# Two transformer blocks in one launch: the norm's factor of the expert layer moves from the activations to the key scores, and the second token tile's preparation is placed anew

## The chip, the core and the metric

The kernel runs on one core of a Trainium2 chip, as one launch. The time is the device time of that launch in microseconds (us). Three runs of the kernel before gave a median of 2097.45 us (2091.12 to 2101.03). A difference of about 0.5%, some 10.5 us, is what a measurement of this kernel can tell from no change.

The core has five engines with their own instruction queues: TensorE (PE, matrix products and transposes), VectorE (DVE), ScalarE (ACT), GpSimd (POOL) and SyncE (SP). Each works through its queue in order. Data moves on 16 DMA engines, which all queues share; here SP's queue (q1) issues plain transfers and POOL's queue (q0) issues indirect ones, the gathers.

## The reference, cut to what matters

Two blocks follow each other on 256 tokens of width 1024. The first is an attention mixer with a feed-forward layer that retrieves experts by product keys (PEER), the second a recurrent mixer with 16 large experts. The change is in the first block, at its feed-forward norm and the retrieval behind it.

```python
h = h + hybrid_mixer(rmsnorm(h, norm_mix), ...)             # attention, ends with merged @ w_out
h = h + peer_ffn(rmsnorm(h, norm_ffn), wq, subkeys, u, v)

def rmsnorm(x, g):
    return x * rsqrt(mean(x * x, -1) + 1e-6) * g

def peer_ffn(h, wq, subkeys, u, v):                          # h is the normalised input
    q = (h @ wq).reshape(T, 8, 2, 128)                       # 8 heads, two half queries
    s = einsum('thpd,hpnd->thpn', q, subkeys)                # 128 key scores for each half
    s1, i1 = top_k(s[:, :, 0], 16)
    s2, i2 = top_k(s[:, :, 1], 16)
    cand = s1[..., :, None] + s2[..., None, :]               # 256 sums
    top_s, pos = top_k(cand, 16)                             # 16 experts of 16384 for each token and head
    w = softmax(top_s)
    act = gelu(einsum('cd,chkd->chk', h, u[idx]))            # dot product with each expert's row of u
    return einsum('chk,chkd->cd', w * act, v[idx])           # weighted sum of its rows of v
```

The norm multiplies a token's whole row by one number, and the scores are linear in that row. So the number may as well be multiplied into the scores. The dot products with `u` need the normalised row itself.

## The kernel before, in words

The 256 tokens stand as two tiles (t = 0 and 1) of 128 tokens, one token to a partition. Eight heads on two tiles make 16 units, and a unit has 16 picks, one expert for each token. So there are 256 picks. One pick is one indirect DMA of 1 MB (`indirect_dma_start`, line 1109): 128 rows of 8 KB, an expert's row of u beside its row of v. A gather lands in one of a few slots in SBUF. The first twelve picks rotate through six slots; later more slots open. A slot is free again when PE has used it.

For each pick DVE makes the dot product with u (`dots`, line 1921), ACT makes gelu and a diagonal matrix of coefficients (`coefficients`, lines 1642 and 1649), and PE multiplies this matrix with the v half and adds it up in PSUM (`picks`, line 1224). Picks are worked on in groups of two at the start (group 0 holds picks 0 and 1, group 8 holds picks 16 and 17). Four picks make a "quad" j, which is the loop index in the programs.

The numbers of the experts must be known before a unit's gathers can start. For unit 0 (tile 0, head 0) the chain is: output projection of the mixer (`project`, L1147, eight pieces), residual on DVE (L1807), squares on ACT, mean on DVE, root on ACT, reciprocal and scaling on DVE (`scale`, L1818 and L1821), transposes on PE (L1156), evacuation to `hT` by ACT (L1519) and DVE (L1826) with the norm's gain, queries (L1167), scores (L1174), evacuation by ACT (L1528), then on DVE the top 16 of each half, of the sums, and the experts' numbers (lines 1847 to 1889, `first_level`, `pairs`, `places`, `experts_of`), a small product on PE that lays them out (`place_numbers`, L1246) and a cast (`keep_numbers`, L1894).

The dot products need tile 0's normalised rows in another layout, every row on 32 partitions' worth of places. DVE writes the rows (`token_row`, L1840), and SP copies them within SBUF by 16 DMAs of 128 KB (L1066). The first dot product waits for all 16 (`first_rows`). In SP's program these copies stand behind a wait for `up_ps` 5 and two weight loads, because the loads overwrite the weights that `up(1, 0)` reads.

While the gathers of tile 0 run, the rest of tile 1 is still to be made: its branch products (`up(1, c)`, L1136), merging on DVE (L1799), its projection, residual, norm, transposes, evacuation, and the split of both tiles' `hT` into a high and a low part (`parts_high` L1543, `parts_low` L1831). The queries of heads 2 to 7 are made for both tiles at once from these parts (`queries`, L1199), with weights split likewise (`split_high` L1549, `split_low` L1837). All this is written by hand into the four programs at the end of `merge_and_peer`, between the groups' dot products, coefficients and picks. No scheduler moves it.

POOL waits, before each gather, for its unit's numbers (`idx_ready`) and for its slot (`slot_free`, counted by the groups that PE has finished). The table of slots is not touched by the change, nor is SP's or POOL's program.

## Time and profile before

| | us |
|---|---|
| median of three runs | 2097.45 |
| the profiled execution's own time | 2095.53 |
| its span, first to last instruction | 2093.7 |
| PE busy | 1397.8 (67%) |
| DVE busy | 755.2 (36%) |
| ACT busy | 420.2 (20%) |
| POOL busy | 414.5 (20%) |

HBM is read at 352 GB/s over the span. The slices of the page, each some 52 us, show the stages: the first mixer up to about 204 us, the step to the expert layer and the gathers from about 204 to 950 us, the second mixer, and from about 1150 us the large experts, where the DMA engines are full to the end. The gathers also fill the DMA engines, except at their start.

A window row gives, for a stretch, the busy time of each engine, the granted clock of TensorE (1.00 is 2.4 GHz, 0.50 is 1.2 GHz), the DMA engines' busy share and the rate. A timeline row gives start, duration, engine, line, operation and, in brackets, how long the engine stood idle before it and what released it.

### The profile page before, as it was taken

To read this page: it belongs to the slowest core of one execution; us is meant where nothing else is said; L and a number is where in the kernel's file an instruction comes from. 1 tells how busy PE (TensorE), PEld (TensorE's weight loads), DVE (VectorE), ACT (ScalarE), POOL (GpSimd) and SP (SyncE) were. 2 spreads that over 40 slices of the span, in tenths; PEclk is the share of its full clock that TensorE was granted. 3 is DMA by queue.
4 is the path that set the end of the run, shared out by engine and by line. 5 is a ranking of instruction groups with operands and counts; after the bars stand their busy time and mean duration, and the time that the engine had idled before them with its cause. 6 is when DMAs were issued, how large, how long until landed. Compare 5 with 4: busy or idle time off the path is not lost. (4 is left out here: it accounts for less than half of the span.)

```text
span 2093.7 us, 24408 instructions
## 1 busy us (share of the span) xinstructions
PE 1397.8 (67%) x9449; PEld 628.2 (30%) x9449; DVE 755.2 (36%) x1686; ACT 420.2 (20%) x1004; POOL 414.5 (20%) x353
## 2 busy tenths in 40 slices
PE   7998967655443433358988977666666666667665
PEld 7887934222000100006887311011111111011111
DVE  4565466777777776656553100000000000000001
ACT  4456132222222211216532100000000000000001
POOL 0141023535444444434540000000000000000000
PEclk9998978877675555679999887777777777877786
DMA  7534579999999999996225899999999999999997
GB/s 268 180 123 143 163 288 361 419 419 420 408 419 421 420 420 420 420 381 256 72 92 239 333 420 420 420 420 421 421 421 421 420 421 420 421 421 421 420 420 315
DMA packets 110711, 739.43 MB, mean 353 GB/s; under 512 B 13472, under 2 KB 14752, under 8 KB 26656
## 3 DMA queue, kind: packets, MB, share of 16 engines
q1 hardware_dynamic: 73472, 469.71, 55.6%
q0 software_dynamic: 36864, 268.45, 31.1%
q8 instruction: 58, 0.95, 0.2%
q14 instruction: 29, 0.24, 0.0%
q10 hardware_dynamic: 288, 0.08, 0.0%
HBM read 735.05 MB, written 1.05 MB: 352 GB/s over the span
## 5 line engine op out<-in xcount | busy, mean ns | idle before, releaser
L2802 PE MATMUL ps<-arena,xe 128*32 128x512 f32 x2016 | 367.9, 823 | 186.4 <-DMA arena<-in_experts_in 185.6
L1224 PE MATMUL ps<-arena 128*32 128x512 f32 x768 | 248.2, 958 | 297.6 <-ACT arena L1649 297.6
L2976 DVE TENSOR_TENSOR low<-low,ps 128x512 f32<-128x512 f32 x16 | 11.0, 688 | 880.1 <-PE ps L2802 880.1
L1109 POOL DMA_INDIRECT arena<-in_peer,arena x192 | 222.2, 1157 | 392.5 <-PE ps L1224 274.0
L1921 DVE CUSTOM_DVE_ANT_0 arena<-arena 128x1024 f32<-128x1024 f32 x192 | 232.9, 1223 | 117.4 <-DMA arena<-in_peer,arena 116.7
L2830 PE MATMUL ps<-arena,hT 128*32 128x512 f32 x1024 | 164.9, 748 | 77.7 <-DMA arena<-in_experts_down 66.2
L3008 POOL TENSOR_TENSOR low<-h,hT 128x512 f32<-128x512 f32 x2 | 2.5, 1264 | 997.3 <-DVE h L2992 997.3
L2802 PEld LDWEIGHTS ps<-arena,xe 128*32 128x32 f32 x2016 | 47.7, 124 | 493.5 <-DMA arena<-in_experts_in 464.0
L1224 PEld LDWEIGHTS ps<-arena 128*32 128x32 f32 x768 | 41.1, 147 | 424.5 <-ACT arena L1649 345.6
L1642 ACT ACTIVATE arena<-arena 128x4 f32<-128x4 f32 (+2 forms) x81 | 16.6, 204 | 470.8 <-DVE arena L1921 470.7
L1224 PE MATMUL ps<-peer_slot,arena 128*32 128x512 f32 x100 | 79.6, 943 | 16.6 <-ACT arena L1649 16.6
L2830 PEld LDWEIGHTS ps<-arena,hT 128*32 128x32 f32 x1024 | 26.2, 123 | 200.1 <-DMA arena<-in_experts_down 158.7
L1224 PE MATMUL ps<-ring,arena 128*32 128x512 f32 x112 | 59.0, 1014 | 33.3 <-ACT arena L1649 33.3
L2819 PE MATMUL ps<-low,og 128*128 128x512 f32 x128 | 72.3, 692 | 11.5 <-ACT low L2890 11.5
L2890 ACT ACTIVATE low<-ps 128x512 f32<-128x512 f32 x32 | 19.1, 597 | 262.3 <-PE ps L2830 262.3
L2887 ACT ACTIVATE hT<-ps 128x512 f32<-128x512 f32 x16 | 9.5, 596 | 306.5 <-PE ps L2809 306.5
L2882 ACT ACTIVATE low<-ps 128x512 f32<-128x512 f32 x16 | 9.6, 597 | 281.6 <-PE ps L2802 281.6
L1279 PE MATMUL ps<-first_h_parts,first_w_parts 128*128 128x256 f32 x480 | 64.1, 293 | 2.5 <-ACT first_h_parts L1579 1.9
L1649 ACT ACTIVATE arena<-arena 128x32 f32<-128x32 f32 x256 | 63.1, 311 | 7.9 <-DVE arena L1909 0.4
L1279 PEld LDWEIGHTS ps<-first_h_parts,first_w_parts 128*128 128x128 f32 x480 | 60.6, 197 | 7.6 <-issue 3.4
L1117 POOL TENSOR_TENSOR first_w_parts<-arena,first_w_parts 128x512 fp32r<-128x512 f32 x36 | 49.2, 1385 | 61.0 <-ACT first_w_parts L1586 60.5
L513 PE MATMUL ps<-first_h_parts,first_w_parts 128*128 128x256 f32 x384 | 50.9, 290 | 3.1 <-POOL first_w_parts L481 2.2
(478 smaller groups left out, 2034.0 us busy)
## 6 DMA issues: line engine op xcount, KB each, us to landing
arena<-in_experts_in SPq DMA_DIRECT2D x252, 1024.0 KB, 26.9
arena<-in_experts_down SPq DMA_DIRECT2D x128, 1024.0 KB, 26.9
ring<-in_stream SPq DMA_DIRECT2D x38, 512.0 KB, 4.4
arena<-in_stream SPq DMA_DIRECT2D x32, 512.0 KB, 3.7
arena<-in_stream SPq DMA_DIRECT2D x14, 1024.0 KB, 8.8
first_out_w<-in_stream SPq DMA_DIRECT2D x8, 512.0 KB, 7.0
arena<-in_peer,arena POOLq DMA_INDIRECT x192, 15.1
arena<-arena SPq DMA_DIRECT2D x16, 128.0 KB, 2.4
```

The lines of the kernel that those rows point to most:

```text
L513: last = nc.tensor.matmul(ps[:, 7, (u % 2) * S:(u % 2 + 1) * S], w[:, k, :], T.parts[:, x, k, :], start=(k == 0 and m == 0), stop=(k == KB ...
L1109: nc.gpsimd.indirect_dma_start(slot(n), None, A["peer"], bass.IndirectOffsetOnAxis(ap=idx[:, u % 3, k:k + 1], axis=0)).then_inc(landed[pla ...
L1117: nc.gpsimd.tensor_tensor(low, half_raw(u, hk), high.bitcast(F32), ALU.subtract).then_inc(f_low, 1)
L1224: last = nc.tensor.matmul(ps[32 * g:32 * (g + 1), 4 + 2 * t + half, :], diag[:, n % DIAGS, :], slot(n)[:, D + half * BANK:D + (half + 1) * ...
L1279: last = nc.tensor.matmul(ps[:, n % 4, half * S:(half + 1) * S], w[:, k, :], T.parts[:, x, k, :], start=(k == 0 and m == 0), stop=(k == KB ...
L1642: nc.scalar.activation(act_out[:, u % 2, some], act_in[:, u % 2, some], ACT.Gelu).then_inc(gelu_done, 1)
L1649: nc.scalar.activation(diag[:, n % DIAGS, :], shares[:, u % 2, n % TOPK, :], ACT.Copy, scale=act_out[:, u % 2, n % TOPK:n % TOPK + 1]).the ...
L1921: nc.vector.tensor_tensor_reduce(slot(n)[:, 0:D], slot(n)[:, 0:D], rows_at[n // FIRST][:, n % G, :], 1.0, 0.0, ALU.mult, ALU.add, act_in[: ...
L2802: last = nc.tensor.matmul(ps[32 * j:32 * (j + 1), 4 + r // KB, :], xe[:, k, :], w[:, j * BANK:(j + 1) * BANK], start=(k == 0), stop=(k == ...
L2819: last = nc.tensor.matmul(ps[:, 2 * t + half, :], og[:, t * P:(t + 1) * P], yb[:, half * BANK:(half + 1) * BANK], start=opening, stop=clos ...
L2830: last = nc.tensor.matmul(ps[32 * j:32 * (j + 1), 6 + half, :], hidT[:, i, 32 * j:32 * (j + 1)], w[:, j, :], start=(i == 0), stop=(i == 3) ...
L2890: nc.scalar.activation(yb[:, half * BANK:(half + 1) * BANK], ps[:, 6 + half, :], ACT.Copy).then_inc(y_ready, 1)
```

## The change

The transposes take the plain sum `h` and no longer wait for the norm. The reciprocal root, one number for each token, is multiplied in when ACT evacuates the key scores. `scale` becomes `invert`, which makes only the reciprocal. In PE's program `up(1, 0)` moves behind the first two heads' scores, the tile 0 transposes move into the projection, the tile 1 transposes move up behind group 3, and `queries(4)`, `queries(5)`, `place_shares(1)` and `scores(2)` are placed anew. In DVE's and ACT's programs the tile 1 steps change places with dot products and coefficients. `keep_scores` writes each tile by its own instruction.

```diff
-            def transposes(t):
-                for b in range(2):
-                    pe.wait_ge(scaled, 2 * t + b + 1)
+            def transposes(t, sides=range(2)):
+                for b in sides:
+                    pe.wait_ge(res_done, 2 * t + b + 1)
...
-            project(0)
-            up(1, 0, 0)
-            up(1, 0, 1)
-            transposes(0)
+            project(0, range(6))
+            transposes(0, range(1))
+            project(0, range(6, 8))
+            transposes(0, range(1, 2))
             pe.wait_ge(wq_loaded, 64)
             first_queries(0)
...
             first_scores(1)
+            up(1, 0, 0)
+            up(1, 0, 1)
             up(1, 1, 0)
+            place_numbers(0)
             up(1, 1, 1)
             up(1, 2, 0)
-            place_numbers(0)
...
             picks(1, slice(1, 2))
+            transposes(1)
             for j in range(2, QUADS):
                 if j == 2:
-                    picks(2, slice(0, 1))
-                    transposes(1)
-                    place_shares(1)
-                    picks(2, slice(1, 2))
+                    picks(2)
+                    pe.wait_ge(h_low, 2)
+                    queries(4)
                 elif j == 3:
                     picks(3, slice(0, 1))
-                    pe.wait_ge(h_low, 2)
-                    queries(4)
+                    place_shares(1)
                     queries(5)
                     picks(3, slice(1, 2))
+                elif j == 4:
+                    picks(4, slice(0, 1))
+                    scores(2)
+                    picks(4, slice(1, 2))
...
             def first_keep_scores(hd):
                 act.wait_ge(sc_ps, hd + 1)
+                act.wait_ge(rstd, 1)
-                                     ACT.Copy).then_inc(sc_sb, 1)
+                                     ACT.Copy, scale=ssq[:, 10:11]).then_inc(sc_sb, 1)
...
-            squares(1, 0)
             coefficients(2)
-            squares(1, 1)
-            root(1)
+            coefficients(3)
             act.wait_ge(out_ps, 2 * NT)
-            split_high(4)
-            coefficients(3)
-            weights(1)
             parts_high(0)
-            split_high(5)
-            coefficients(4)
             evacuate(1)
             parts_high(1)
+            split_high(4)
+            coefficients(4)
+            squares(1, 0)
+            squares(1, 1)
+            split_high(5)
             coefficients(5)
+            weights(1)
+            root(1)
+            coefficients(6)
+            coefficients(7)
...
-            def scale(t):
+            def invert(t):
                 dve.wait_ge(root_done, t + 1)
-                link(nc.vector.reciprocal(ssq[:, 10 + t:11 + t], ssq[:, 8 + t:9 + t]))
-                for b in range(2):
-                    cols = slice(b * BANK, (b + 1) * BANK)
-                    nc.vector.tensor_scalar(xs[:, t, cols], h[:, t, cols], ssq[:, 10 + t:11 + t], None, ALU.mult).then_inc(scaled, 1)
+                nc.vector.reciprocal(ssq[:, 10 + t:11 + t], ssq[:, 8 + t:9 + t]).then_inc(rstd, 1)
+                dve.wait_ge(rstd, t + 1)
...
             residual(0, 1)
+            evacuate(0)
             mean(0)
-            scale(0)
-            evacuate(0)
+            invert(0)
...
             experts_of(1)
             residual(1, 1)
+            keep_numbers(1)
+            parts_low(0)
+            dots(4)
+            evacuate(1)
+            parts_low(1)
+            split_low(4)
+            dots(5)
             mean(1)
-            keep_numbers(1)
-            scale(1)
-            split_low(4)
-            dots(4)
+            split_low(5)
             share_out(1)
-            evacuate(1)
-            split_low(5)
-            parts_low(0)
-            dots(5)
-            parts_low(1)
+            invert(1)
+            dots(6)
+            dots(7)
+            keep_shares(1)
```

The first place is PE between tile 0's projection (L1147) and the first heads' queries (L1167) and scores (L1174); L1136 is a branch product of tile 1 (16 products are one `up(1, c)`), L1156 a transpose, L1246 the layout of unit 0's numbers.

```order
-L1147 MATMUL ps<-first_out_w,arena 128x128 x64
-L1136 MATMUL ps<-arena,ring 128x128 x16
-L1156 MATMUL ps<-ident,arena 128x128 x8
+L1147 MATMUL ps<-first_out_w,arena 128x128 x48
+L1156 MATMUL ps<-ident,h 128x128 x4
+L1147 MATMUL ps<-first_out_w,arena 128x128 x16
+L1156 MATMUL ps<-ident,h 128x128 x4
 L1167 MATMUL ps<-hT,arena 128x128 x16
 L1174 MATMUL ps<-arena 128x128 x2
 L1167 MATMUL ps<-hT,arena 128x128 x16
 L1174 MATMUL ps<-arena 128x128 x2
```

`up(1, 0)` no longer stands ahead of the transposes, and half of the transposes stands two pieces before the projection's end. Its place is now behind the last row shown; SP's copies of tile 0's rows wait for it.

The second place is DVE from unit 1's numbers on, first before the change: L1807 is the residual, L1821 the scaling, L1921 a dot product, L1826 the evacuation of tile 1, L1837 and L1831 low parts.

```order
245 L1807 TENSOR_TENSOR h<-h,ps 128x512
248 L1894 CAST arena<-ps 128x16
250 L1821 TENSOR_SCALAR arena<-h,ffn_ss 128x512 x2
251 L1837 TENSOR_TENSOR first_w_parts<-ring,first_w_parts 128x1024
252 L1921 ISA arena<-arena 128x1024
254 L1921 ISA peer_slot,arena<-peer_slot,arena 128x1024
258 L1826 TENSOR_SCALAR hT<-ps,gains 128x128 x4
260 L1831 TENSOR_TENSOR first_h_parts<-hT,first_h_parts 128x8x128
261 L1921 ISA arena<-arena 128x1024
```

And after the change, where the same lines are L1818 (residual), L1903 (cast), L1840 (low part of `hT`), L1930 (dot product), L1835 (evacuation), L1846 (low part of weights) and L1829 (reciprocal):

```order
244 L1818 TENSOR_TENSOR h<-h,ps 128x512
245 L1903 CAST arena<-ps 128x16
246 L1840 TENSOR_TENSOR first_h_parts<-hT,first_h_parts 128x8x128
247 L1930 ISA arena<-arena 128x1024
251 L1835 TENSOR_SCALAR hT<-ps,gains 128x128 x4
252 L1840 TENSOR_TENSOR first_h_parts<-hT,first_h_parts 128x8x128
253 L1846 TENSOR_TENSOR first_w_parts<-ring,first_w_parts 128x1024
254 L1930 ISA arena<-arena 128x1024
263 L1829 RECIPROCAL ffn_ss<-ffn_ss 128x1
```

Group 4's dot products (247) still stand before the evacuation and group 5's (254) behind it and both low parts; the norm's reciprocal (263) now stands behind group 5.

## Rows read from the trace of the kernel before

**Rows 1.** The page: 40 slices of some 52 us, and the last chain.

```profile
GB/s 268 180 123 143 163 288 361 419 419 420 408 419 421 420 420 420 420 381 256 72 92 239 333 420 420 420 420 421 421 421 421 420 421 420 421 421 421 420 420 315
...
SPq 24%; DMA 14%; PE 5%; issue 2%; DVE 0%; ACT 0%; ACTq 0%; DVEq 0%
```

**Rows 2.** Windows: length, busy PE, PEld, DVE, ACT, POOL; PEclk, DMA share, GB/s.

```profile
245.00:250.00 5.00, 4.53 (x41) 4.34 (x40) 4.73 (x26) 1.43 (x3) 0.00 (x0) 1.00 0.80 183
...
270.00:280.00 10.00, 8.59 (x59) 5.35 (x58) 8.64 (x25) 2.09 (x8) 4.31 (x4) 1.00 0.96 358
280.00:290.00 10.00, 3.78 (x40) 3.48 (x38) 6.19 (x15) 3.92 (x6) 1.87 (x2) 0.78 0.90 376
290.00:300.00 10.00, 6.53 (x16) 1.11 (x16) 3.26 (x7) 6.85 (x13) 1.87 (x2) 0.50 0.32 106
300.00:310.00 10.00, 3.56 (x20) 1.92 (x20) 7.34 (x13) 2.93 (x8) 1.88 (x2) 0.67 0.84 316
310.00:320.00 10.00, 9.60 (x56) 5.63 (x53) 5.21 (x10) 2.53 (x7) 5.11 (x5) 0.86 0.37 126
```

**Rows 3.** Timeline of PE, from tile 0's projection to its first queries.

```profile
219.00 14.74 PE L1147 MATMUL ps<-first_out_w,arena 128*128 128x128 f32 x128
...
233.58 3.74 PE L1136 MATMUL ps<-arena,ring 128*128 128x128 f32 x32
237.16 1.04 PE L1156 MATMUL ps<-ident,arena 128*128 128x128 f32 x8
239.08 3.81 PE L1167 MATMUL ps<-hT,arena 128*128 128x128 f32 x32 [0.89 <-ACT hT L1519]
```

**Rows 4.** Timeline of DVE: tile 0's norm, first dot product, tile 1's residual and evacuation.

```profile
235.97 0.88 DVE L1821 TENSOR_SCALAR arena<-h,ffn_ss 128x512 f32<-128x512 f32 x2
...
261.87 1.23 DVE L1921 CUSTOM_DVE_ANT_0 arena<-arena 128x1024 f32<-128x1024 f32 x1 [0.57 <-DMA arena<-in_peer,arena]
...
285.32 0.68 DVE L1807 TENSOR_TENSOR h<-h,ps 128x512 f32<-128x512 f32 x1
...
302.66 1.12 DVE L1826 TENSOR_SCALAR hT<-ps,gains 128x128 f32<-128x128 f32 x4 [9.13 <-PE ps L1156]
```

**Rows 5.** Timeline of SP's queue: weight loads (L83), then row copies (L1066).

```profile
237.35 0.80 SPq L83 DMA_DIRECT2D ring<-in_stream x2
240.82 10.89 SPq L1066 DMA_DIRECT2D arena<-arena  x16
```

**Rows 6.** Issue to landing: row copies, loads issued at 252.5 to 252.9, at 315.5 to 318.4.

```profile
DMA to landing us min/median/max: 2.4/2.4/3.5
...
DMA to landing us min/median/max: 3.7/4.2/4.6
...
DMA to landing us min/median/max: 9.4/9.8/10.3
```

**Rows 7.** Timeline of POOL: the first gather, the seventh, the seventeenth.

```profile
254.97 1.15 POOL L1109 DMA_INDIRECT arena<-in_peer,arena  x1 [76.10 <-DVE arena L1894]
...
269.10 1.92 POOL L1109 DMA_INDIRECT arena<-in_peer,arena  x1 [6.78 <-PE ps L1224]
...
313.67 1.79 POOL L1109 DMA_INDIRECT arena<-in_peer,arena  x1 [10.49 <-PE ps L1224]
```

**Rows 8.** Timeline of PE: group 3, tile 1's transposes, groups 5 and 6.

```profile
291.35 3.63 PE L1224 MATMUL ps<-arena 128*32 128x512 f32 x8 [5.63 <-ACT arena L1649]
...
300.65 1.97 PE L1156 MATMUL ps<-ident,arena 128*128 128x128 f32 x8
...
309.26 3.63 PE L1224 MATMUL ps<-arena 128*32 128x512 f32 x8 [6.44 <-ACT arena L1649]
313.28 1.91 PE L1224 MATMUL ps<-arena 128*32 128x512 f32 x8 [0.40 <-ACT arena L1649]
```

**Rows 9.** Timeline of ACT: tile 1's evacuation, the high part of a tile.

```profile
301.81 1.14 ACT L1519 ACTIVATE hT<-ps,gains 128x128 f32<-128x128 f32 x4 [4.76 <-PE ps L1156]
303.88 1.06 ACT L1543 ACTIVATE first_h_parts<-hT 128x1024 fp32r<-128x1024 f32 x1 [0.93 <-DVE hT L1826]
```

More of the change, by code:

```diff
@@ L1007, in merge_and_peer @@
         "no_ready", "no_ps", "share_ready", "share_ps", "shares", "row_ps", "row_kept", "first_rows"))
-    squares_done, mean_done, root_done, scaled, bank_ready, h_act, h_dve, h_high, h_low = (sem(f"ffn_{n}") for n in (
-        "squares", "mean", "root", "scaled", "bank_ready", "h_act", "h_dve", "h_high", "h_low"))
+    squares_done, mean_done, root_done, rstd, bank_ready, h_act, h_dve, h_high, h_low = (sem(f"ffn_{n}") for n in (
+        "squares", "mean", "root", "rstd", "bank_ready", "h_act", "h_dve", "h_high", "h_low"))
     q0_ps, w_high, w_low, unit_done, q_sb = (sem(f"ffn_{n}") for n in ("q0_ps", "w_high", "w_low", "unit_done", "q_sb"))
@@ L1150, in project @@
                         last.then_inc(out_ps, 1)
-            def transposes(t):
-                for b in range(2):
-                    pe.wait_ge(scaled, 2 * t + b + 1)
+            def transposes(t, sides=range(2)):
+                for b in sides:
+                    pe.wait_ge(res_done, 2 * t + b + 1)
                     for k in range(4):
-                        last = nc.tensor.transpose(ps[:, 2 * t + b, k * P:(k + 1) * P], xs[:, t, (4 * b + k) * P:(4 * b + k + 1) * P],
+                        last = nc.tensor.transpose(ps[:, 2 * t + b, k * P:(k + 1) * P], h[:, t, (4 * b + k) * P:(4 * b + k + 1) * P],
                                                    ident[:, :])
@@ L1438, in _ @@
                 if j == 4:
-                    scores(2)
                     queries(6)
@@ L1537, in second_keep_scores @@
                 nc.scalar.activation(sc[:, 1, 2 * hd:2 * hd + 2, :], ps[:, 2 + hd, 0:2 * NKEYS].rearrange("p (c k) -> p c k", c=2),
-                                     ACT.Copy).then_inc(sc_sb, 1)
+                                     ACT.Copy, scale=ssq[:, 11:12]).then_inc(sc_sb, 1)
             def parts_high(t):
@@ L1556, in keep_scores @@
                 act.wait_ge(sc_ps, hd + 1 if hd < 4 else hd + 3)
-                nc.scalar.activation(sc[:, :, 2 * hd:2 * hd + 2, :], ps[:, 2 + hd % 2, :].rearrange("p (t c k) -> p t c k", t=NT, c=2),
-                                     ACT.Copy).then_inc(sc_sb, 1)
+                if hd == 2:
+                    act.wait_ge(rstd, 2)
+                for t in range(NT):
+                    last = nc.scalar.activation(sc[:, t, 2 * hd:2 * hd + 2, :], ps[:, 2 + hd % 2, 2 * t * NKEYS:2 * (t + 1) * NKEYS].rearrange("p (c k) -> p c k", c=2),
+                                                ACT.Copy, scale=ssq[:, 10 + t:11 + t])
+                last.then_inc(sc_sb, 1)
             def weights(u):
@@ L1669, in _ @@
             coefficients(1)
-            squares(1, 0)
             coefficients(2)
-            squares(1, 1)
-            root(1)
+            coefficients(3)
             act.wait_ge(out_ps, 2 * NT)
-            split_high(4)
-            coefficients(3)
-            weights(1)
             parts_high(0)
-            split_high(5)
-            coefficients(4)
             evacuate(1)
             parts_high(1)
-            coefficients(5)
-            for j in range(3, QUADS):
+            split_high(4)
[3 more added lines that the diff above has]
+            split_high(5)
+            coefficients(5)
+            weights(1)
+            root(1)
+            coefficients(6)
+            coefficients(7)
+            split_high(6)
+            keep_queries(2)
+            split_high(7)
+            for j in range(4, QUADS):
                 for i in of_quad(j):
                     coefficients(i)
-                if j == 3:
-                    split_high(6)
-                    keep_queries(2)
-                    split_high(7)
+                    if i == of_quad(4)[0]:
+                        keep_scores(2)
                 if j == 4:
-                    keep_scores(2)
                     second_keep_queries(0)
@@ L2052, in _ @@
             residual(0, 1)
+            evacuate(0)
             mean(0)
-            scale(0)
-            evacuate(0)
+            invert(0)
             dve.wait_ge(peer_consts, 32)
-            dve.wait_ge(h_act, 4)
-            dve.wait_ge(h_dve, 4)
             token_row(0)
-            merge(1, 0)
             nc.vector.reduce_sum(stacked[:, :], ident[:, :].rearrange("p (g r) -> p r g", g=4), AX.X)
@@ L2066, in _ @@
             share_out(0)
-            for c in range(1, 4):
+            for c in range(4):
                 merge(1, c)
@@ L2097, in _ @@
                     choose_at.setdefault(at, []).append((i, u))
-            for j in range(3, QUADS):
-                if j == 3:
-                    keep_shares(1)
+            for j in range(4, QUADS):
                 for n, i in enumerate(of_quad(j)):
```

2 lines of the change are left out of this document (1 added, 1 removed).

## The prediction

> **What bounds the kernel now.** I read the page first [rows 1]. Its slices show two long stretches in which the DMA engines move about 420 GB/s without a gap: the gathers (slices 8 to 17, from some 366 us on) and the large experts at the end. The chain that ended last is SP's queue and the expert loads, so the end only moves if the expert stage starts earlier. That stage follows the second mixer, which follows the last gather. The gathers are a stream of fixed size, 256 MB. So the change is worth what it does to the point at which the stream becomes full, and nothing else: the slices before the full ones hold 288 and 361 GB/s.
>
> Next I read the windows over that start [rows 2]. Against 421 GB/s the five windows from 270 to 320 us lose 1.5, 1.1, 7.5, 2.5 and 7.0 us, together 19.6 us. So the hole lies at 290 to 320 us. What ends last there is read from the timelines. POOL stands before the seventeenth gather for 10.49 us until PE has finished a group [rows 7]; that group is group 5, which ran only at 309.26 [rows 8]. DVE had waited 9.13 us for tile 1's transposes [rows 4], and PE had reached these at 300.65, behind groups 3 and 4 [rows 8]. Group 5's dot products stood on DVE behind the evacuation, a low part of weights and one of `hT`. So tile 1's preparation does hold up the dot products, as a wait of the whole stream. The first gather starts at 254.97 [rows 7], also behind a chain: tile 0's norm, transposes, queries, scores and choice.
>
> **The change part by part. First, tile 0's chain to the first gather.** The two scalings of 0.88 us go [rows 4]. Alone that gives little: they end at 236.85, and PE was busy with `up(1, 0)` until 237.16 anyway [rows 3]. What counts is that `up(1, 0)` (3.74 us) moves away and half of the transposes comes early. The projection's 128 rows take 14.74 us, so six of eight pieces end at 230.05, half the transposes add 0.52, the last two pieces 3.69: 234.3. Residual (0.68), the other transposes (0.52) and DVE's evacuation (1.12, as in [rows 4]) bring 236.8. The first half of the queries needs only ACT's half, which was evacuated long before, and runs in that time from 235.6 to 237.5; the second half ends at 239.4. Before, the queries ended at 239.08 + 3.81 = 242.9 [rows 3], so this is 3.5 us earlier. Squares, root and reciprocal lie beside these queries, so the factor is there when the scores are. From there on the chain is the same, except that `place_numbers(0)` stands behind three halves of `up`, which costs some 0.2. The first gather issues at 254.97 - 3.3 = 251.7.
>
> **Second, the copies of tile 0's rows.** SP's program is unchanged, and in it the 16 copies stand behind a wait for `up(1, 0)`. Before, this product ended at 237.3 and SP issued two loads at 237.35, then the copies from 240.82, for 10.89 us [rows 5]. Now `up(1, 0)` runs behind the second head's scores. These end, 3.5 us earlier than before, at about 245.4, so it ends at about 249.1, the loads go out until 249.9 and the copies until 260.8. With 2.4 us to land [rows 6] that is 263.2 at the best, where it was 254.1. `token_row` itself is made earlier; this does not help. The first dot product, at 261.87 before [rows 4], now waits for the copies, and behind it on DVE's queue stand `keep_shares(0)`, the whole choice of unit 1, and every later dot product.
>
> The copies also no longer have the DMA engines to themselves. Before, they ran ahead of the first gather and kept the engines 0.80 busy for 10.89 us [rows 2, 5], about 8.7 us of DMA time. Now some 13 of 16 are still to be moved when the gathers' bytes begin (about 252.8), that is 7 us. A 512 KB load beside gathers took 9.4 to 10.3 us from issue to landing, against 3.7 to 4.6 alone [rows 6]. So from both sides: the copies land at 263.2 if gathers do not hold them up, and at 252.8 + 15 + 7 + 2.4 = 277 if all six first gathers (15 us, at 2.5 each) go ahead of them. The load's row shows a stretch of 2.0 (9.4 to 4.6) to 2.8 (10.3 to 3.7), and 7 us stretched so, with the landing, give 269 to 275. I take 270, near the end that the smaller stretch gives, because the last of the six gathers are issued late and leave gaps.
>
> The Trainium skill, "DMA: Bandwidth & Descriptors", section "Queues, rings and completion order", says that each DMA engine takes turns between the queues that have work, packet by packet. By that rule nothing lets the late copies go first, and with equal turns 7 us become 14 and the copies land at 269; this speaks against the change. The trace agrees as far as its row goes, and goes beyond it at the row's upper end, 275, which would cost 5 us more.
>
> For the stream the copies cost 7 us of its time less the 3.3 us of the earlier start: the sixth gather lands at about 278 instead of 274.4 (261.87 + 5 x 2.5). The seventh gather followed the first dot product by 7.2 us (269.10 [rows 7] less 261.87), so it comes at 277. The stream runs nearly dry there, no more.
>
> **Third, tile 1's chain.** I add it up from the first dot product at 270. Before, from there to the end of unit 1's numbers, where the residual of tile 1 starts (285.32 [rows 4]), it took 23.5 us, of which DVE stood still at most 5.2 (1.4 and 3.8 in two windows [rows 2]). With the gathers now landed I take off 4: 289.5. The residual, the numbers and group 3 (1.91 us, or 3.63 at the clock's lower level [rows 8]) bring 293. Now tile 1's transposes follow at once (1.04 [rows 3]), ACT's evacuation (1.14), the high part of tile 1 and one of weights (1.06 each) [rows 9], and group 4's coefficients (0.7): group 4 runs at about 298.5. Beside it DVE makes the two low parts and group 5's dot products (four passes of 1.2): these end at 301, coefficients and picks bring 305. Some ten handovers between engines lie in this chain; rows of this kind show 0.25 to 0.93 us of idle time for one ([rows 3, 4, 8, 9], the short ones), which adds 4: 309. The seventeenth gather, freed by group 5, issues at 309 instead of 313.67.
>
> So the first dot product comes 8 us later, and the hole behind it is 12.7 us shorter. Group 5 to the gathers is the last wait of the hole; from there the stream was full, and behind it the order of later steps is nearly the same (`keep_scores` in two instructions instead of one costs ACT some 0.2 us six times, beside a stream that DMA bounds; one table load on ACT goes). I take a gain of 4.5 us.
>
> The sum is made against the profiled execution, 2095.5: 2091. This execution lies 1.9 us below the median of the runs, 2097.45. On the median's scale the forecast is 2093.
>
> **The rivals.** (a) The hole closes almost whole: the copies land at 263 to 265, DVE starts 2 us later instead of 8, and group 5 comes at 303. For it: before, the copies were paced by SP's issue, 0.68 us each, and left the engines a fifth of their time [rows 2, 5]. Against it: the load's landing time beside gathers [rows 6]. The seventeenth gather comes 313.67 - 303 = 10.7 us earlier, and the two windows before 290 may give back up to 2.6: 2097.45 - 12 = 2085.
>
> (b) Slower: the wait for the copies takes the place of the one removed. If the six gathers go first, the copies land at 277, 7 us behind my value; PE stands idle from the third piece of tile 1's projection (about 266) until 279, and the groups behind it run at the granted 0.50 instead of 1.00, as groups 3 and 5 did, for 1.7 us more each [rows 2, 8]. Group 5 is then done at 309 + 7 + 3 x 1.7 = 321, 7.5 us later than before, and two more such groups bring 11 us: 2108. It decides as soon as the copies land behind about 274. For it: nothing in SP's program was moved along. Against it: POOL takes over 1 us to issue a gather [rows 7], so the queue of gathers is not full at once.
>
> (c) No effect: the gain is made, and given back where unit 2 is chosen. Its scores, ACT's evacuations and PE's second queries stand in the same order on three engines behind group 8 as before, and if they, and not group 5, set when the stream is full, nothing is left of 4.5 us. For it: the page's slice from 314 to 366 us still holds only 361 GB/s, so something was lost behind the hole too [rows 1]. Against it: these steps follow tile 1's transposes and move with them. 2097.
>
> **How the numbers follow.** My forecast (2087 to 2100) has 0.42, (a) 0.22, (b) 0.16, (c) 0.20. The range to hold 8 in 10 goes from 2081, inside (a), to 2108, at (b). About 0.5%, 10.5 us, is what a measurement can tell from no change: faster means below 2087, slower above 2108. Faster takes eight tenths of (a) and a little over a tenth of the forecast: 0.18 + 0.06 = 0.24. Slower takes six tenths of (b) and a sixth of (c): 0.10 + 0.03 = 0.13. The same keeps 0.63.
>
> **What the profile after would show.** Right: the first gather at about 251.7, SP's copies from about 250 to 261 or later, landing in 5 us or more each instead of 2.4, DVE idle for 8 to 10 us before the first dot product at about 270; transposes of tile 1 right behind group 3; no idle time of 9 us on DVE before tile 1's evacuation; windows from 290 on fuller than before, and windows around 278 to 283 with a small loss. Wrong: copies that land by 264 (then (a)), PE at 0.50 from 270 on and a hole at 280 (then (b)), or a full stream that starts no earlier than about 320 though group 5 came early (then (c)).

## The result: slower by two to three parts in a thousand

The kernel after took 2103.34 us (median of 12 runs, 2093.48 to 2107.71), the kernel before beside it 2094.85 us (12 runs, 2090.69 to 2101.03). The ratio is 1.0032 [1.0019, 1.0046]. Timed again later, unedited, it took 2098.6 us (12 runs) against 2094.21 us, ratio 1.002 [1.0004, 1.0035]. So the change loses 4.4 to 8.5 us. Both are less than the 10.5 us that stand ahead as the least difference to be told from no change; the two intervals of 12 runs each lie just above 1, so a small loss is likely and no more. The forecast was a gain of 4.5 us, to 2093. The measured time lies inside the range, on the other side of no change.

The profiled execution of after took 2103.84 us, its span 2102.1 us. In it the gathers' stage starts 2.6 us earlier than before (SP's first load of the stage at 201.99, where it was 204.59). I take that for chance, since the first mixer is not edited and a later kernel with the new order ("loads behind") started at 205.15; but the six other executions with the new order started at 201.9 to 202.8, the four with the old one at 203.0 to 205.0, so it is not shown. From here on "in the stage" means: less the start of that load in the same execution.

The page, as in [rows 1]: rate by slice, and the chain that ended last.

```profile
GB/s 270 179 120 167 109 290 388 419 420 420 407 419 421 420 420 420 420 379 238 90 73 210 329 420 419 420 420 420 421 420 421 420 421 420 420 421 420 421 420 318
...
SPq 23%; DMA 14%; PE 6%; issue 2%; DVE 0%; ACT 0%; ACTq 0%; DVEq 0%
```

The end is still SP's queue and the expert loads. Of the early slices the seventh is fuller (388 instead of 361), the fifth is emptier. The windows show why (columns as in [rows 2]):

```profile
250.00:260.00 10.00, 10.00 (x97) 9.85 (x96) 3.54 (x9) 0.00 (x0) 4.67 (x5) 1.00 1.00 282
260.00:270.00 10.00, 3.02 (x28) 2.83 (x26) 0.00 (x0) 0.00 (x0) 0.00 (x0) 0.89 1.03 282
270.00:280.00 10.00, 0.00 (x0) 0.00 (x0) 2.33 (x5) 0.00 (x0) 0.00 (x0) 0.50 1.01 326
280.00:290.00 10.00, 8.65 (x43) 4.15 (x44) 8.56 (x32) 1.47 (x6) 3.21 (x3) 0.75 0.46 165
290.00:300.00 10.00, 9.17 (x76) 6.74 (x76) 9.06 (x23) 2.54 (x7) 3.30 (x4) 1.00 0.99 396
300.00:310.00 10.00, 5.05 (x22) 1.53 (x18) 8.82 (x16) 5.94 (x14) 2.37 (x2) 0.77 0.91 339
310.00:320.00 10.00, 8.58 (x53) 4.48 (x52) 5.65 (x12) 5.93 (x12) 5.13 (x6) 0.89 0.75 281
```

The hole of 106, 316 and 126 GB/s at 290 to 320 us has become 396, 339 and 281. In its place the three windows from 260 to 290 hold 282, 326 and 165 where before held 424, 358 and 376. From 260 to 280 the DMA engines are busy to the full (1.03, 1.01) and still move only 282 to 326: they carry copies as well as gathers (the two queues are below). DVE, ACT and POOL do nothing at all from 260 to 270. The timelines name the wait. First PE, then SP, POOL, DVE and PE again, answering to [rows 3, 5, 7, 4, 8].

```profile
227.42 0.60 PE L1156 MATMUL ps<-ident,h 128*128 128x128 f32 x4
...
232.37 0.66 PE L1156 MATMUL ps<-ident,h 128*128 128x128 f32 x4 [0.78 <-DVE h L1818]
...
242.44 5.52 PE L1136 MATMUL ps<-arena,ring 128*128 128x128 f32 x48
```

```profile
246.21 0.81 SPq L83 DMA_DIRECT2D ring<-in_stream  x2
247.07 10.97 SPq L1066 DMA_DIRECT2D arena<-arena  x16
258.08 2.11 SPq L83 DMA_DIRECT2D ring<-in_stream  x2
```

```profile
248.68 1.14 POOL L1109 DMA_INDIRECT arena<-in_peer,arena  x1 [70.64 <-DVE arena L1903]
...
285.25 1.35 POOL L1109 DMA_INDIRECT arena<-in_peer,arena  x1 [26.77 <-PE ps L1224]
...
314.26 0.94 POOL L1109 DMA_INDIRECT arena<-in_peer,arena  x1 [0.81 <-PE ps L1224]
```

```profile
277.67 1.23 DVE L1930 CUSTOM_DVE_ANT_0 arena<-arena 128x1024 f32<-128x1024 f32 x1 [19.08 <-DMA arena<-arena]
...
303.04 1.12 DVE L1835 TENSOR_SCALAR hT<-ps,gains 128x128 f32<-128x128 f32 x4
```

```profile
281.35 3.62 PE L1224 MATMUL ps<-arena 128*32 128x512 f32 x8 [18.33 <-ACT arena L1658]
...
301.00 1.09 PE L1156 MATMUL ps<-ident,h 128*128 128x128 f32 x8
...
310.92 2.55 PE L1224 MATMUL ps<-arena 128*32 128x512 f32 x8 [0.25 <-ACT arena L1658]
```

`up(1, 0)` now starts at 242.44 (the first 32 of these 48), SP's loads follow at 246.21, so SP issues the copies from 247.07, and the gathers start 1.6 us behind them, at 248.68. The first dot product stands 19.08 us for a copy ("DMA arena<-arena"), where before it stood 0.57 us for a gather. POOL then has no free slot for 26.77 us, PE idles for 18.33 us and runs group 0 at the clock's lower level (3.62 us for eight products, 1.91 for eight at the upper level in [rows 8]). What the change does for tile 1 is also there: the transposes follow group 3 at 301.00, and DVE's evacuation at 303.04 has no idle time, where it had 9.13.

The copies' landing times, as in [rows 6], and the two queues between 258 and 276 us, where both have work throughout (packets, MB, share of 16 engines' time):

```profile
DMA to landing us min/median/max: 4.9/11.9/20.1
```

```profile
q0 software_dynamic: 503, 3.70, 74.5%
q1 hardware_dynamic: 501, 1.36, 27.8%
```

### The profile page after: what moved, and what is told of

The parts are those of the page before. It is cut to its first block and busy times, and to the rows that moved or that the text cites. A ratio compares the mean times of both kernels' runs of the same rounds, so it can differ in the third digit from the quotient of the medians.

```text
span 2102.1 us, 24412 instructions
## 1 busy us (share of the span) xinstructions
PE 1399.3 (67%) x9449; PEld 630.4 (30%) x9449; DVE 751.6 (36%) x1682; ACT 420.3 (20%) x1009; POOL 410.8 (20%) x353
## 5 line engine op out<-in xcount | busy, mean ns | idle before, releaser
L1930 DVE CUSTOM_DVE_ANT_0 arena<-arena 128x1024 f32<-128x1024 f32 x192 | 233.4, 1225 | 131.8 <-DMA arena<-in_peer,arena 112.0
L1117 POOL TENSOR_TENSOR first_w_parts<-arena,first_w_parts 128x512 fp32r<-128x512 f32 x36 | 48.8, 1371 | 62.0 <-ACT first_w_parts L1595 61.2
## 6 DMA issues: line engine op xcount, KB each, us to landing
arena<-arena SPq DMA_DIRECT2D x16, 128.0 KB, 11.9
```

The costliest lines, as they stand in the source:

```text
L1117: nc.gpsimd.tensor_tensor(low, half_raw(u, hk), high.bitcast(F32), ALU.subtract).then_inc(f_low, 1)
L1930: nc.vector.tensor_tensor_reduce(slot(n)[:, 0:D], slot(n)[:, 0:D], rows_at[n // FIRST][:, n % G, :], 1.0, 0.0, ALU.mult, ALU.add, act_in[: ...
```

## Experiments

All times in the stage, of one profiled execution each: first copy issued, first gather issued, first dot product, seventeenth gather, end of the stage (issue of the second mixer's constants, L1083), then the second mixer's length (to the issue of the router's weights), and the median of the timed runs (the kernel before took 2094.2 to 2096.3 beside them; "before, again" ran once).

| kernel | copy | gather 1 | dot 1 | gather 17 | end | 2nd mixer | us |
|---|---|---|---|---|---|---|---|
| before | 36.2 | 50.4 | 57.3 | 109.1 | 747.3 | 167.1 | 2094.85 |
| before, again | 36.2 | 50.4 | 57.0 | 109.2 | 748.1 | 169.7 | 2097.96 (one) |
| after | 45.1 | 46.7 | 75.7 | 112.3 | 751.0 | 174.2 | 2103.34 |
| after, again | 45.1 | 46.7 | 73.7 | 109.9 | 750.4 | 172.2 | 2098.6 |
| rows first | 34.2 | 46.7 | 56.5 | 94.2 | 733.2 | 173.8 | 2082.88 |
| up back | 36.8 | 48.8 | 61.3 | 97.1 | 735.9 | 173.8 | 2084.33 |
| before, up late | 51.0 | 52.7 | 81.0 | 129.8 | 768.9 | 168.7 | 2116.86 |
| gathers held | 45.1 | 60.3 | 66.2 | 105.3 | 745.4 | 172.6 | 2095.83 |
| factor alone | 36.8 | 49.3 | 56.8 | 107.1 | 750.0 | 168.2 | 2096.92 |
| rows first, group 4 | 34.2 | 46.7 | 56.5 | 96.9 | 732.1 | 173.3 | 2083.74 |
| loads behind | 44.2 | 46.7 | 71.4 | 107.5 | 746.5 | 173.5 | 2099.38 |

The theory that went into the first four runs, A: the late copies cost all that is lost, and tile 1's new order is a gain. The rivals, B: the new order itself is what is lost; C: the loss lies in the second mixer.

**Rows first** (SP's program of after):

```diff
-            sync.wait_ge(up_ps, 5)
-            for u in range(4, 6):
-                late_ring.issue(sync, u - 4, T.stream1(G_WQ + u))
             sync.wait_ge(row_ready, 1)
...
+            sync.wait_ge(up_ps, 5)
+            for u in range(4, 6):
+                late_ring.issue(sync, u - 4, T.stream1(G_WQ + u))
```

> The changed kernel, with one edit in SP's program: the 16 row copies stand ahead of the wait for up(1, 0) and the two weight loads, not behind them. Theory A (the late copies hold up the first dot product and all behind it): the copies are issued from about 236 us, land by about 250 before any gather's bytes flow, DVE's wait of 19 us before the first dot product falls to under 5, the seventeenth gather issues at about 303 instead of 314, and the kernel is 8 to 14 us faster than the changed one, 2090 to 2095, at or a little under the kernel before. Theory B (the new order of tile 1's steps is itself the slower one): the first dot product comes early, but the time stays within 3 us of the changed kernel's. Theory C (the loss lies in the second mixer behind the gathers, where TensorE's granted clock falls): the gathers end some 10 us earlier, but the time falls by 5 us or less.

Measured: 2082.88 us (6 runs), ratio to before 0.9933 [0.9907, 0.9959]. SP, DVE, and one window of it:

```profile
236.65 11.24 SPq L1063 DMA_DIRECT2D arena<-arena  x16
```

```profile
258.93 1.22 DVE L1930 CUSTOM_DVE_ANT_0 arena<-arena 128x1024 f32<-128x1024 f32 x1
```

```profile
290.00:300.00 10.00, 8.09 (x40) 3.76 (x40) 7.42 (x16) 7.51 (x16) 5.38 (x5) 0.87 0.62 232
```

The first dot product waits for nothing. The seventeenth gather comes 15 us earlier in the stage than before. With three lines moved in SP's program the change is a gain of 0.7%, and this kernel is faster than both. A holds, B falls, and the gain over after is 16 to 20 us, above the 8 to 14 that A expected. C falls as the main cause, since the time drops by as much as the stage (17 to 18 us); the second mixer's length stays at 173.8, though, some 5 us over before.

**Up back** (PE's program of after):

```diff
             project(0, range(6, 8))
+            up(1, 0, 0)
+            up(1, 0, 1)
             transposes(0, range(1, 2))
...
             first_scores(1)
-            up(1, 0, 0)
-            up(1, 0, 1)
             up(1, 1, 0)
```

> The changed kernel, with up(1, 0) at its old place, behind tile 0's projection, ahead of the second half of the transposes. SP's program as in the changed kernel, so the copies follow up(1, 0) early again. Theory A: copies issued by about 236 to 238 us and landed by 251, DVE's wait under 5 us, first gather 2 to 3 us later than in the changed kernel, time 6 to 12 us under the changed kernel's. Theory B: within 3 us of it. Theory C: gathers end earlier by 8, time falls by 5 or less.

Measured: 2084.33 us (6 runs), ratio 0.9945 [0.9923, 0.9966]. The copies start at 239.52 and each lands in 2.4 to 3.2 us. The first gather comes 2.1 us later than in after, and the kernel is still 14 to 19 us faster, more than the 6 to 12 expected: the early first gather was worth little, the late copies cost much.

**Before, up late** (before, with only `up(1, 0)` and its merge moved):

```diff
             project(0)
-            up(1, 0, 0)
-            up(1, 0, 1)
             transposes(0)
...
             first_scores(1)
+            up(1, 0, 0)
+            up(1, 0, 1)
             up(1, 1, 0)
+            place_numbers(0)
             up(1, 1, 1)
             up(1, 2, 0)
-            place_numbers(0)
...
-            merge(1, 0)
...
-            for c in range(1, 4):
+            for c in range(4):
                 merge(1, c)
```

> The kernel before, with one part of the change alone: up(1, 0) and its merge stand behind the first two heads' scores, as in the changed kernel; scaling, transposes and tile 1's order are as before. Theory A: the copies land 10 to 20 us later than before, DVE waits for them, and the time is 8 to 18 us over the kernel before (the hole of tile 1's chain stays, too): 2103 to 2113. Theory B: the first gather comes 2 to 3 us earlier and the time is within 4 us of the kernel before.

Measured: 2116.86 us (6 runs), ratio 1.0104 [1.0082, 1.0127], more than the 2103 to 2113 expected. Its first dot product:

```profile
283.99 1.23 DVE L1921 CUSTOM_DVE_ANT_0 arena<-arena 128x1024 f32<-128x1024 f32 x1 [18.42 <-DMA arena<-arena]
```

The move alone costs 23 us when tile 1's order of before stands behind it: the copies come late, and the first gather does not come 2 to 3 us earlier, as B expected, but 2.3 us later. I had reckoned that the old hole would swallow a part of the delay; it did not: the first dot product is 24 us later in the stage, the seventeenth gather 21 us.

**After, again:** no edit.

> The changed kernel once more, unedited, for a second profile and for runs on the same chip as the three others. Theory A and B: 0.2 to 0.5% over the kernel before, nearly all of it there when the last gather has landed. Theory C: the stretch from the end of the gathers to the experts' first loads differs from the first profile by several us, as the clock's falls lie elsewhere; if these falls are chance, the profiled times scatter by 5 us and the medians do not.

Measured: 2098.6 us, ratio 1.002 [1.0004, 1.0035]. The first dot product stood 17.12 us for a copy.

**Gathers held** (POOL's program of after). The question is now why the copies land so late: S, copies and gathers share the DMA engines; L, they are late because they are issued late.

```diff
+                    if n == 0:
+                        pool.wait_ge(first_rows, 16 * 16)
                     nc.gpsimd.indirect_dma_start(slot(n), None, A["peer"],
```

> The changed kernel, but the first gather waits until the 16 copies of tile 0's rows have landed; nothing else is edited. Theory S (copies and first gathers share the DMA engines, so 16 copies and six gathers finish together): alone the copies land 2.4 us after their last issue, at about 260.5 on this trace's axis, the first gather issues there instead of at 248.7, its bytes arrive 6.9 us later and the first dot product starts at 267 to 268 without a wait for copies, 8 to 10 us earlier than the 277.7 (and 275.6) of the changed kernel although the first gather comes 12 us later; the time falls by 5 to 10 us, to 2091 to 2097. Theory L (the copies land late because of their late issue alone, gathers beside them do not matter): the copies land at about 277 as before, the first gather comes after that, the first dot product at 284 or later, 2110 us or more.

Measured: 2095.83 us (10 runs), ratio 0.9994 [0.9975, 1.0014], as S expected; the interval overlaps that of "after, again", so it is the trace that decides. The copies' landing, SP's queue between 250 and 260 us, POOL's first gather, and the first dot product:

```profile
DMA to landing us min/median/max: 2.9/4.5/5.5
```

```profile
q1 hardware_dynamic: 837, 2.42, 99.2%
```

```profile
263.15 1.15 POOL L1111 DMA_INDIRECT arena<-in_peer,arena  x1 [86.94 <-DMA arena<-arena]
```

```profile
269.03 1.23 DVE L1932 CUSTOM_DVE_ANT_0 arena<-arena 128x1024 f32<-128x1024 f32 x1 [9.62 <-DMA arena<-in_peer,arena]
```

S holds: the first gather was held back by 13.6 us, and the first dot product came 7.5 to 9.5 us earlier in the stage, the end of the stage 5 to 6 us earlier. Without gathers beside them SP's loads and copies took 16.1 us (247.03, the first load, to 263.15), with them 31.5 (246.21 to 277.67) and 29.5 in the second execution of after: nearly double, though much of this time lies before the gathers' bytes begin. The gather that waits for the copies started 1.8 us later in the stage than I had expected (60.3 for 58.5). The two loads of 512 KB ahead of the copies in the same queue are the likely reason; no run without gathers has the copies ahead of the loads at this late place.

**Loads behind** (SP's program of after; the copies still wait for `up(1, 0)`):

```diff
             sync.wait_ge(up_ps, 5)
-            for u in range(4, 6):
-                late_ring.issue(sync, u - 4, T.stream1(G_WQ + u))
...
+            for u in range(4, 6):
+                late_ring.issue(sync, u - 4, T.stream1(G_WQ + u))
```

> The changed kernel, but the two 512 KB weight loads that stand between the wait for up(1, 0) and the 16 copies are issued behind the copies; the copies still wait for up(1, 0). Theory S2 (SP's queue and the gathers' queue share the DMA engines equally, and SP's queue carries the loads ahead of the copies): the loads are a third of the 3.1 MB that SP's queue has to move until the last copy lands, and the copies start 0.9 us earlier, so the last copy lands some 5 us earlier, the first dot product starts at 272 to 274 instead of 275.6 to 277.7, still far behind the 259 of early copies; the time falls by 2 to 4 us against the changed kernel, to 2096 to 2100. Rival (the gathers take the engines first, whatever else SP's queue holds): the copies land 1 us earlier, with their earlier issue, the time does not change: 2098 to 2103.

Measured: 2099.38 us (10 runs), ratio 1.0004 [0.9985, 1.0023], not to be told from after. In the trace, which shows it better than the time:

```profile
276.52 1.22 DVE L1930 CUSTOM_DVE_ANT_0 arena<-arena 128x1024 f32<-128x1024 f32 x1 [14.77 <-DMA arena<-arena]
```

In the stage that is 71.4, which is 2.3 and 4.3 us earlier than in the two executions of after, 0.9 of it by the earlier issue. That is more than the 1 us of the rival and on after's axis 273.4, inside the 272 to 274 of S2: the loads ahead of the copies are a part of the delay, not all. S2's equal sharing does not hold as time, as the two queues' rows of after show.

**Factor alone** (before, with the norm's part only: `invert`, the scores' factor, `h` into the transposes; `up(1, 0)` stays in front of the second half of tile 0's transposes, and tile 1's steps keep their places):

```diff
-            project(0)
+            project(0, range(6))
+            transposes(0, range(1))
+            project(0, range(6, 8))
             up(1, 0, 0)
             up(1, 0, 1)
-            transposes(0)
+            transposes(0, range(1, 2))
...
-            scale(1)
+            invert(1)
```

> The kernel before with only the norm's part of the change: transposes of the plain sum, factor on the key scores, half of tile 0's transposes inside its projection; up(1, 0) stands where it stood (before the second half of these transposes) and tile 1's steps keep the order of before. Theory A (the new order of tile 1's steps makes the gain that shows once the copies are early): the first gather is 1 to 2 us earlier within the stage, the hole at 290 to 320 us stays, the copies land before the first gather; 2091 to 2095 us, no difference from before. Rival (the shorter chain to the first gather makes the gain): 2083 to 2086 us, as with up(1, 0) put back in the changed kernel.

Measured: 2096.92 us (10 runs), ratio 0.9996 [0.9976, 1.0016], no difference from before, as A expected. The old hole is there:

```profile
290.00:300.00 10.00, 6.84 (x17) 1.14 (x17) 2.98 (x7) 6.54 (x13) 1.87 (x2) 0.52 0.34 114
```

```profile
301.10 1.12 DVE L1831 TENSOR_SCALAR hT<-ps,gains 128x128 f32<-128x128 f32 x4 [7.88 <-PE ps L1156]
```

So the factor on the scores makes the first gather 1.1 us earlier and by itself buys nothing that can be measured. Beside "up back" (2084.33), which differs from it in tile 1's order and in the places of the first merge and of `place_numbers(0)`, it shows that the gain is in the main the new order's.

**Rows first, group 4** (ACT's program of "rows first"):

```diff
             evacuate(1)
+            coefficients(4)
             parts_high(1)
             split_high(4)
-            coefficients(4)
```

> The changed kernel with the copies ahead of the wait for up(1, 0) and, on ScalarE, group 4's coefficients ahead of tile 1's high part and a high part of weights (2.1 us together) instead of behind them. If the groups' coefficients still bound the hole that is left at 283 to 293 us: group 4's products start some 2 us earlier (about 287.5 instead of 289.9), the two gathers behind it too, and the time is 0 to 2 us below the 2083 us of the kernel with the copies moved alone: 2080 to 2083. If group 5, whose dot products now wait longer for tile 1's low part (it waits for the later high part), bounds it: the same or 1 us slower, 2083 to 2084.

Measured: 2083.74 us (8 runs), ratio 0.9934 [0.9914, 0.9953], the same as "rows first", as expected if group 5 bounds the hole. Groups 4 and 5 on PE, here and then in "rows first":

```profile
287.58 0.62 PE L1224 MATMUL ps<-arena 128*32 128x512 f32 x1 [1.95 <-ACT arena L1658]
...
294.46 3.62 PE L1224 MATMUL ps<-arena 128*32 128x512 f32 x8 [4.96 <-ACT arena L1658]
```

```profile
289.91 1.06 PE L1224 MATMUL ps<-arena 128*32 128x512 f32 x1 [4.94 <-ACT arena L1658]
...
293.79 1.91 PE L1224 MATMUL ps<-arena 128*32 128x512 f32 x8 [0.67 <-ACT arena L1658]
```

The stage of "rows first" began 0.4 us later. Group 4 came 1.9 us earlier in the stage, as expected; group 5's row then stood 4.96 us and ran at the lower level (3.62 instead of 1.91), so the seventeenth gather came 2.6 us later. One gain paid for the other.

**Before, again:** no edit, one execution, for the second mixer.

> The kernel before, unedited, one more look. In two profiles of kernels built on before, the second mixer's stretch (from the issue of its first constants to that of the router's weights) took 167 to 169 us, in four built on the changed kernel 172 to 174, in code that the change does not touch. If that is a chance of each execution (the granted clock falls at places that differ from one execution to the next): this look may show anything from 167 to 174. If it belongs to the kernel: 167 to 169 again.

Measured: 169.7 us, just above the 167 to 169 expected if it belongs to the kernel, and inside the 167 to 174 expected if it is chance; so it decides nothing by itself. With it, four executions (of three kernels) with tile 1's order of before show 167.1 to 169.7, seven (of six kernels) with the new order 172.2 to 174.2. Two of these executions, "before, again" and "after, again", enter the second mixer at the same time (952.36 and 952.35) and PE's busy time agrees within 0.02 us in every window of 5 us until 1050. Then they part, and the clock does not always fall in the same one: from 1060 to 1065 it is 0.66 in "before, again" and 1.00 in "after, again". "Before, again" first and then "after, again", from 1085 to 1105:

```profile
1085.00:1090.00 5.00, 3.46 (x45) 3.06 (x41) 3.12 (x5) 2.08 (x3) 4.76 (x7) 1.00 0.00 0
1090.00:1095.00 5.00, 5.00 (x33) 4.41 (x32) 2.06 (x3) 0.59 (x1) 0.16 (x1) 0.66 0.00 0
1095.00:1100.00 5.00, 5.00 (x57) 4.62 (x56) 2.79 (x9) 1.19 (x2) 0.00 (x0) 1.00 0.02 3
1100.00:1105.00 5.00, 5.00 (x44) 4.19 (x42) 2.89 (x10) 0.59 (x1) 0.00 (x0) 1.00 0.01 2
```

```profile
1085.00:1090.00 5.00, 4.09 (x26) 3.65 (x27) 2.94 (x5) 0.71 (x3) 2.78 (x4) 0.77 0.00 0
1090.00:1095.00 5.00, 5.00 (x27) 4.34 (x26) 1.37 (x2) 0.89 (x2) 0.00 (x0) 0.50 0.00 0
1095.00:1100.00 5.00, 5.00 (x27) 4.45 (x27) 2.16 (x8) 0.09 (x1) 0.00 (x0) 0.50 0.01 3
1100.00:1105.00 5.00, 5.00 (x52) 4.66 (x52) 1.44 (x3) 1.18 (x2) 0.00 (x0) 0.87 0.00 0
```

The same code, PE busy in both, and the granted clock stands at 0.50 in the one for two whole windows, in the other for a part of one. Why the kernels with the new order fall on the slower side each time is not settled; the code there is the same, and no row names a cause.

## Why the prediction was wrong, step by step

| step | predicted, in the stage | measured in after (two executions) |
|---|---|---|
| first gather | 251.7 - 204.6 = 47.1 | 46.7, 46.7 |
| copies issued until | 260.8 - 204.6 = 56.2 | 56.1, 55.7 |
| first dot product | 270 - 204.6 = 65.4 | 75.7, 73.7 |
| first dot product to gather 17 | 39 | 36.6, 36.2 (before 51.8) |
| gather 17 | 104.4 | 112.3, 109.9 (before 109.1) |
| end of the stage against before | -4.5 | +3.0 (mean of two executions each) |
| second mixer against before | 0 | +4.8 (mean of two executions each) |

**What bounds it: right.** In all eleven traces the stage ends 635 to 643 us behind the seventeenth gather, in nine of them 638 to 641 ("rows first, group 4" has 635, "factor alone" 643). The point at which the stream is full decides.

**First step: right.** The first gather comes 3.7 us earlier, 3.3 were expected, by the order shown. It buys nothing while the copies are late: the gathers only start to compete with them sooner.

**Second step: the mechanism right, its size wrong. This is the step that failed.** "I take 270, near the end that the smaller stretch gives": the first dot product came 8 to 10 us later than that, at 278 to 280 on before's axis, past the upper bound of 277. What was mis-sized is the stretch of the copies beside the gathers: 2.0, by which "7 us become 14", was taken, and the traces show 2.8 to 3.0. The upper end that the prediction read from the load's rows, 2.8, was the nearer one; it gave 275.

The rest that SP's queue still had to move when the gathers' bytes began was sized about right, but by luck: two errors cancel. The prediction left out the two 512 KB loads in front of the copies, for which it counted only 0.8 us of issue. And it let the gathers' bytes begin 1.1 us behind their issue (252.8 for 251.7). In after they begin 3.8 us behind it, and even in before 1.9 (256.8 for 254.97). From 248 to 252.4 the trace of after has packets of SP's queue alone:

```profile
q1 hardware_dynamic: 419, 1.39, 102.3%
```

So the loads had time to pass. In "gathers held", from the same place in the stage (253.3, as its stage starts 0.8 us later) to the gather that waits for the copies (263.15), the rest takes 9.9 us; the prediction has 7 and 2.4 to land, 9.4. Beside the gathers it took 25.2 and 23.2 us in the two executions of after (from 252.4 to the first dot product), where the prediction gave it 17.2 (252.8 to 270). Less the landing of 2.4, which the prediction does not stretch, that is 22.8 and 20.8 for 7.5.

A rule in the Trainium skill, "DMA: Bandwidth & Descriptors", section "Queues, rings and completion order", says that each DMA engine takes turns between the queues that have work, a packet at a time. The trace agrees by the number of packets, 503 against 501 between 258 and 276 us.

The prediction read such turns as equal times. They are not: with the larger packets the gathers had 74.5% of the engines' time and SP's queue 27.8%. SP's queue moved 28 packets in a us there; in "gathers held" it moved 84 between 250 and 260, three times as many. "Loads behind" bears it out: with the loads gone from in front the first dot product still came at 71.4 in the stage, 6 us later than predicted.

**"The stream runs nearly dry there, no more": wrong by the same.** The seventh gather came at 83.3 and 81.0 in the stage instead of 72.4, some 7 us behind the first dot product, as predicted from before, and a new hole of 165 GB/s at 280 to 290 is the price.

**Third step: right, and a little too small.** From the first dot product to the seventeenth gather 36.2 to 36.6 us, 39 predicted, 51.8 before. "Rows first" shows what it is worth, together with the first step, when nothing stands in front: 14.5 us at the end of the stage, 11 us of the median.

**The sum.** Predicted: 12.7 gained less 8 lost. Measured at the seventeenth gather, as means of two executions of each kernel: 15.6 gained, 17.5 lost. Then 4.8 us in the second mixer, which no step spoke of and whose cause is open. The mean of the two profiled executions of each kernel differs by 5.7 us: 3.0 of the stage, 4.8 of the second mixer, less some 2.5 of an earlier start that I take for chance. The miss of the stage is 7.5 us, from the 4.5 gained that were forecast to the 3.0 lost; without the second mixer's part the two kernels would differ by 0.9 us.

**The rivals.** (b) was nearest: the wait for the copies did take the place of the one removed, PE did idle, and the clock did fall. The signs that were set for it are in the windows: 0.50 from 270 to 280, and a hole of 165 GB/s behind it. The gathers did not go first, though: SP's queue kept 27.8%. Its 2108 was too high because only groups 0 and 4 and a part of group 5 ran at the lower level, not three groups and two more, and because tile 1's order gained more. (a) is what "rows first" is: 2083 measured, 2085 reckoned for copies that are in time. (c) falls: the end follows the seventeenth gather.

## What to carry to other kernels

When an instruction is moved, look at what waits for it on other queues: moving one product behind the scores moved 2 MB of copies, which nobody had edited, into the first gathers, and turned a gain of 0.7% into a loss of 0.2 to 0.3%. For a transfer that will run beside another queue, count every byte in its own queue up to the one that is waited for, loads in front of it included, and look in a trace for the share that it gets while both queues have work: here 28% of the time and a third of its pace alone, not half. An early start of the stream was worth nothing here, where what uses it up waited for something that shares the same engines.

## What the runs showed of the hardware that I had not expected

- The DMA engines were busy to the full (1.00 to 1.03) at 282 GB/s with copies within SBUF and gathers in flight, against 420 to 424 with gathers alone; with loads and copies alone ("gathers held", 250 to 260 us) at 244.
- With both queues at work they moved as many packets each (503 and 501) and had 74.5% and 27.8% of the engines' time, at 7.4 and 2.7 KB a packet.
- Holding all gathers back by 13.6 us made the stage shorter by 5 us, since the copies that gate their use came through at once.
- The granted clock in the second mixer stood at 0.50 for 10 us on end while PE was busy throughout, in "after, again", and not in "before, again", with the same instructions from the same arrival time. The executions had parted by then: in the window before, PE was busy for 4.09 us of 5 in the one and 3.46 in the other. This is left open.
